# Scale and shift of the decay tanh in a recurrence: on ScalarE in place of GpSimd

### Which function is being tuned?

```python
w_logit = p['rwkv_w0'] + jnp.einsum('btdr,drc->btdc', jnp.tanh(wl), p['rwkv_w2'])
decay = jnp.exp(-jnp.exp(-jax.nn.softplus(-w_logit) - 0.5))
...
def step(S, inp):
    r_t, w_t, kk_t, a_t, k_t, v_t = inp
    sa = jnp.einsum('bhvk,bhk->bhv', S, -kk_t)
    S = S * w_t[:, :, None, :] + sa[..., None] * (kk_t * a_t)[:, :, None, :] + v_t[..., None] * k_t[:, :, None, :]
    return S, jnp.einsum('bhvk,bhk->bhv', S, r_t)
```

### Which lines change?

Each tanh pass on ScalarE is followed at once by a second ScalarE pass over the same tile, a copy with scale 0.5 and bias 0.5, which now raises `sg_ready`. The GpSimd function `decay` and its calls go. The numbers computed are the same.

```diff
                         done(act.activation(sg[:, d, :], bank[:, 0:TOK], ACT.Tanh, scale=0.5, bias=half_bias[:, 4 * d + j:4 * d + j + 1]
                                        ), decay_done)
+                        done(act.activation(sg[:, d, :], sg[:, d, :], ACT.Copy, scale=0.5, bias=0.5), sg_ready)
...
-                    def decay(g):
-                        pool.wait_ge(decay_done, since(l, decay_done, g + 1))
-                        done(pool.tensor_scalar(sg[:, g % 2, :], sg[:, g % 2, :], 0.5, 0.5, ALU.mult, ALU.add), sg_ready)
-
...
                     for g in range(2):
-                        decay(g)
-                    for g in range(2):
                         rate(g)
                         keys(g)
                     for j in range(NB):
                         nxt, old = j + 1 < NB, j >= 1
-                        if nxt:
-                            decay(2 * j + 2)
-                            decay(2 * j + 3)
```

### Where does the old version spend its time?

How to read it: one execution, slowest core, us unless ns; L and a number is a source line. 1 busy time by engine, 2 the same in 40 slices (tenths; PEclk the granted TensorE clock), 3 DMA queues, 4 the chain that set the end, 5 groups by cost and what they waited for, 6 DMA issues and landing times.

```text
span 2531.1 us, 56074 instructions
## 1 busy us (share of the span) xinstructions
PE 2379.6 (94%) x23632; PEld 2228.0 (88%) x23632; DVE 1365.5 (54%) x2301; ACT 1032.3 (41%) x1677; POOL 338.9 (13%) x330
## 2 busy tenths in 40 slices
PE   6999999999978889999999999999999788899998
PEld 5899989889977779999989999998899677899998
DVE  3434365477488656344443344645765776554444
ACT  3333244355644335333343333444556343353332
POOL 0000032000033304000120001220000332130002
PEclk8999999999999999999999999999999899999999
DMA  8875734333300023554557755343232000344442
GB/s 298 263 220 182 219 93 130 87 95 92 98 13 4 29 56 118 168 176 126 158 180 234 214 181 181 102 117 92 86 93 84 3 4 29 88 117 125 126 122 86
DMA packets 468550, 309.32 MB, mean 122 GB/s; under 512 B 15330, under 2 KB 427468, under 8 KB 468172
## 3 DMA queue, kind: packets, MB, share of 16 engines
q1 hardware_dynamic: 468032, 305.65, 40.3%
q10 hardware_dynamic: 268, 0.09, 0.0%
HBM read 302.30 MB, written 3.41 MB: 121 GB/s over the span
## 4 chain that ended last, share of the span: by engine, by line
PE 85%; DVE 8%; issue 3%; ACT 2%; POOL 1%; DMA 1%; SPq 0%; DVEq 0%; ACTq 0%; POOLq 0%
PE acc L902 22%; PE acc L904 21%; PE acc L903 21%; PE pb L1306 4%; PE acc L1306 2%; PE pb L979 2%; PE pb L987 1%; PE pb L1233 1%; DVE w_lo L2324 1%; PE pb L994 1%; PE pb L902 1%; DMA modx<-in_w_mod 1%; DVE merged L2627 0%; DVE gr L2728 0%; PE pb L1253 0%
## 5 line engine op out<-in xcount | busy, mean ns | idle before, releaser
L902 PE MATMUL acc<-xm_hi,w_hi 128*128 128x384 f32 x2288 | 786.4, 344 | 27.9 <-DVE xm_lo L2334 23.7
L2324 DVE TENSOR_TENSOR w_lo<-raw,w_hi 128x1024 fp32r<-128x1024 f32 (+2 forms) x432 | 531.4, 1230 | 509.5 <-ACT w_hi L1729 501.0
L904 PE MATMUL acc<-xm_hi,w_lo 128*128 128x384 f32 x2288 | 773.2, 338 | 0.0
L903 PE MATMUL acc<-xm_lo,w_hi 128*128 128x384 f32 x2256 | 761.8, 338 | 0.0
L1729 ACT ACTIVATE w_hi<-raw 128x1024 fp32r<-128x1024 f32 (+2 forms) x432 | 446.2, 1033 | 317.4 <-PE acc L904 223.5
L902 PEld LDWEIGHTS acc<-xm_hi,w_hi 128*128 128x128 f32 x2288 | 436.1, 191 | 58.4 <-issue 44.2
L904 PEld LDWEIGHTS acc<-xm_hi,w_lo 128*128 128x128 f32 x2288 | 435.3, 190 | 0.0
L903 PEld LDWEIGHTS acc<-xm_lo,w_hi 128*128 128x128 f32 x2256 | 430.6, 191 | 0.5
L902 PE MATMUL acc<-h_hi,w_hi 128*128 128x384 f32 x704 | 238.8, 339 | 0.0
L904 PE MATMUL acc<-h_hi,w_lo 128*128 128x384 f32 x704 | 237.1, 337 | 0.0
L903 PE MATMUL acc<-h_lo,w_hi 128*128 128x384 f32 x704 | 237.0, 337 | 0.0
(11 more groups left out here) (394 smaller groups left out, 3465.6 us busy)
## 6 DMA issues: line engine op xcount, KB each, us to landing
raw<-in_ffn_w_in SPq DMA_DIRECT2D x176, 512.0 KB, 4.1
modw<-in_w_mod SPq DMA_DIRECT2D x69, 1024.0 KB, 6.5
raw<-in_w_in SPq DMA_DIRECT2D x114, 512.0 KB, 4.1
raw<-in_ffn_w_out SPq DMA_DIRECT2D x64, 512.0 KB, 3.8
raw<-in_w_up SPq DMA_DIRECT2D x24, 512.0 KB, 3.5
raw<-in_ffn_w_out SPq DMA_DIRECT2D x26, 384.0 KB, 3.2
raw<-in_w_out SPq DMA_DIRECT2D x16, 512.0 KB, 3.9
modx<-in_w_mod SPq DMA_DIRECT2D x3, 1024.0 KB, 9.2
```

What stands on the lines that cost most here:

```text
L902: pe.matmul(out, lhs[0], rhs[0], start=first, stop=False)
L903: pe.matmul(out, lhs[0], rhs[1], start=False, stop=False)
L904: return pe.matmul(out, lhs[1], rhs[0], start=False, stop=last)
L2324: done(dve.tensor_tensor(w_lo[:, c % SPL, 0:w], raw[:, c % RAW, 0:w], w_hi[:, c % SPL, 0:w].bitcast(F32), ALU.subtract), lo_done)
```

### What were the times without the change?

| what | value |
| --- | --- |
| time, median of 3 runs | 2531.28 us (2528.71 to 2531.55) |
| the profiled execution's own time | 2532.87 us |
| its span | 2531.1 us |
| TensorE matmul busy | 2379.6 us (94%) |
| VectorE busy | 1365.5 us (54%) |
| ScalarE busy | 1032.3 us (41%) |
| GpSimd busy | 338.9 us (13%) |
| chain that ended last | TensorE 85%, VectorE 8%, issue 3%, ScalarE 2%, GpSimd 1% |
| GpSimd scale and shift of `sg` (L2246) | 16 passes, median 514 ns |

### Faster or slower?

Run time stayed within half a per cent, up by 0.26%.

The changed kernel took 2537.36 us (median of 12 runs, 2528.63 to 2542.82) against 2529.91 us before (median of 12 runs beside them, 2524.15 to 2534.79). The ratio is 1.0026 with a 95% interval of 1.0016 to 1.0036: a small loss, clear of noise, between 4 and 9 us. Single executions of either kernel scatter by more than that, so the profiled execution (2535.01 us, span 2533.1 us, 2.0 us over the one before) doesn't carry the size of the loss by itself.

What follows compares the result with a forecast made beforehand. TensorE carries most of the kernel, but a serial chain through ScalarE bounds each tile's start. Tile 1's 2.2 us, tile 2's 1.7 us, and 0.1 us twice each for tile 0 and first pair sum to 4.3 us: 2535.6 us, range 2532.3 to 2539.0.

Steps and rivals of the forecast that it cites:

- The end is set by a serial chain through ScalarE: Start of each channel tile: waits run through both tanh passes and the lt copy to VectorE; added passes delay matmuls behind.
- The price of a pass: ScalarE: one added SBUF-to-SBUF pass takes 523 ns, 0.55 us with the gap, so 1.1 us per tile before lt.
- Tile 1: Tile 1 of the recurrence: the full 1.1 us is lost in both layers, 2.2 us.
- Tile 2: Tile 2 of the recurrence: VectorE, itself late with kt, absorbs 0.25 us; 0.85 us lost in both layers, 1.7 us.
- Tile 0: Tile 0: ScalarE's 0.37 us wait for TensorE before lt and a second VectorE pause leave 0.1 us lost, twice.
- The first pair of each layer: Ahead of the recurrence: its passes lie under projection matmuls, 0.1 us lost, twice.
- GpSimd's relief: Two GpSimd passes per tile removed: not on the chain, consumer comes microseconds later on VectorE, so it buys nearly nothing.
- The likeliest case: Whole kernel: changed time within 0.2% of the time before, chance 0.58.

Runs made afterwards that it cites:

- two runs with the first pair alone: Kernel before, with only each layer's first pair scaled on ScalarE, by two passes (2532.49 us) or ten (2532.72 us); tile pairs stay on GpSimd.

### Why was the prediction right, and which terms were off?

The main cause is the place of the new passes. In tiles 1 and 2 of each layer the changed kernel's chain runs on ScalarE from the tanh of the next tile's decays straight to the copy of the second Gram block (lt), and from there over VectorE to the state scan on TensorE. The change puts two passes of 0.52 us into it, and the state scan starts 0.95 to 1.11 us later in each of these four tiles, 4.13 us in all. With the same passes moved behind that copy the kernel took 2528.19 us, a ratio to the time before of 0.9994 (95% interval 0.9984 to 1.0004), against 1.0026 (1.0016 to 1.0036) for the change.

- "The end is set by a serial chain through ScalarE": right for tile 1. In tile 2 the chain before ran over VectorE's own work and came through ScalarE only with the change, as the forecast's term for it says. With two more passes behind each tanh of the tiles the ratio rose to 1.0095 (1.0083 to 1.0107).
- The price of a pass, forecast as 0.55 us with its gap: right. It measured 0.522 us, and starts 0.55 us before the next instruction.
- Tile 1, forecast as 1.1 us in each layer: the copy is 1.11 us later, the state scan 0.96 and 0.95 us. The pass that VectorE makes over lt behind the copy (xt) took 0.57 us in place of 0.73 us (0.60 us in two further traces with this tile as before), which the forecast did not have.
- Tile 2, forecast as 0.85 us in each layer because VectorE is late there by itself: the state scan starts 1.11 us later in both layers. VectorE's lateness took 0.15 us and not 0.25 us, and xt took 1.03 us in place of 0.89 us. The errors in tiles 1 and 2 have opposite signs and partly cancel, which is luck.
- Tile 0, forecast as 0.1 us in each layer, because ScalarE's wait of 0.37 us before lt and a second pause of VectorE take the rest: mis-sized in layer 0. The second pause (1.02 us, until the next lt) stood in a trace in which TensorE ran at 0.50 for about 3.9 us behind the first tanh. In layer 1, where it did so again, nothing was lost (0.02 us at the last lt). In layer 0 of the changed kernel it did so for 1.7 us only, and the last lt came 0.76 us later than in a trace with tiles as before and a like clock.
- The first pair of each layer, forecast as 0.1 us: not resolved with the change's own two passes there (ratio 1.0008, 0.9999 to 1.0018), but with ten passes there the ratio was 1.0002 (0.9992 to 1.0011). It lies under the wait for the projection.
- GpSimd's relief, forecast to buy nearly nothing: right in sum, but not because GpSimd is without effect there. Its passes beside xt make that pass of VectorE longer or shorter; the change won 0.03 to 0.16 us in each tile 1 and lost 0.14 us in each tile 2 by it.

The forecast's sum was 4.3 us. The traces show 4.1 to 4.4 us in tiles 1 and 2 and between nothing and 0.76 us in each tile 0, so 4.1 to 5.9 us. The time of the runs rose by 0.26%, 4 to 9 us, where 0.17% was forecast, and 2537.36 us lies in the range of 2532.3 to 2539.0 us. The likeliest case was named as a loss within 0.2%, and the measured one is a little beyond, with 0.17% inside its interval of 0.16% to 0.36%. What stays open is the rest up to the middle of the interval, 6.6 us. The changed kernel's 12 runs show a mean granted clock of 0.9743 and the 29 later runs of the kernel before 0.9750, and slower runs tend to have lower clocks in both; whether the longer pauses cause that now and then, as they did with three passes behind each tanh, was not isolated.

### What carries over to other kernels?

An engine at 41% busy can still be the one in a serial stretch: before a pass is moved to it, look at what stands right behind it in that engine's own order, not at its share. If work must go there, put it behind the instruction that others wait for, into the next wait of the engine; the same passes cost 0.26% ahead of the copy and nothing that the runs resolve behind it.

When the effect is as small as the scatter of the runs, repeat the suspected cost several times in one place: a single pair of passes gave 1.0008 and decided nothing, five times as many gave 1.0002 and did. Measure such a cost at a point right behind it, too: the distance from the tanh to the state scan repeated within 0.13 us in three traces with the same instructions in the tile, where the length of a whole tile differed by up to 2.7 us.

### What did the runs show of the hardware that was not expected?

A delay on another engine can cost more than its own length. With 2.2 us more per tile in front of the lt copy, 13.2 us over six tiles, the tiles grew by 17.93 us. TensorE's pauses of 3.35 and 3.81 us ahead of the state scan, in tiles 1 and 2 of both layers, each came with a granted clock of 0.50, the level of 1.2 GHz, that set in late in the pause or just behind it; in tile 1 of layer 0 it held from about 775 to past 781 us. Pauses of 1.78 and 2.24 us in the same places came with none in the changed kernel's trace. The pause alone doesn't decide it: in tile 0 of layer 1 of the kernel before, a pause of 2.08 us (until 2004.56 us) came with 0.50 up to about 2011 us.

Such half-speed stretches also come and go between executions of much the same work. From the first pair's tanh to the gate behind it in layer 0 it took 8.58 us before (689.51 - 680.93) and 10.18 us in the changed kernel (692.65 - 682.47), since TensorE stayed at 0.50 longer there, about 6.8 us against 3.4 us; in the kernel with the passes behind lt, which has the same instructions at this place, it took 8.58 us again, and in the two runs with the first pair alone 10.18 and 10.17 us. A difference of 1.6 us between two single traces is no evidence of the change by itself.

A pass of VectorE was longer where GpSimd worked beside it. The pass xt, the same instruction on 128x384 each time, took 0.56 us with the passes behind lt in tile 2 of layer 1, where GpSimd's pass began only behind it; 0.73 us in tile 1 of layer 0 before, where a pass of GpSimd ran beside its first 0.3 us (until 767.61 us); and 1.03 us in tile 2 of layer 1 of the changed kernel, where two passes of GpSimd ran beside nearly all of it (from 2062.07 and 2063.15 us). GpSimd's spans in a trace are rough.
